# Rotary embedding of a differential attention: the swap of halves by transfers that ScalarE begins, in place of a TensorE product

## The chip, the cores and the metric

The kernel runs on one core of one Trainium2 chip. Its time is the device time of one execution in microseconds (us); three executions are given. Besides them there is one profiled execution, from which all rows below come. Engines are named as in the profile: PE is TensorE's matmul, PEld its weight load, DVE is VectorE, ACT is ScalarE, POOL is GpSimd, SP is SyncE, and SPq is the stream in which SP starts transfers.

## What is computed

Two blocks of two layers each run over 256 tokens of width 1024. The first block's layer projects x by one wide matrix and feeds three branches: a chunked state space scan, a differential attention and a cross attention to 256 memory tokens. The change lies in the differential attention alone, which both layers of the first block have:

```python
def _apply_rope(t, cos, sin):          # t: (batch, tokens, 8 heads, 2, 64)
    half = DIFF_HEAD_DIM // 2
    t1, t2 = tf[..., :half], tf[..., half:]
    return jnp.concatenate([t1 * c - t2 * s, t1 * s + t2 * c], axis=-1)
...
q = _apply_rope(dq.reshape(Bsz, S, DIFF_HEADS, 2, DIFF_HEAD_DIM), cos, sin)
k = _apply_rope(dk.reshape(Bsz, S, DIFF_HEADS, 2, DIFF_HEAD_DIM), cos, sin)
o = _diff_attention(q, k, v, lam)      # softmax of two halves, first minus lam times second
```

So each of q and k becomes `t * cos + swap(t) * sin`, where `swap` exchanges the two halves of 32 of every 64 features and one half has a minus sign.

## The kernel before

Features lie on the 128 partitions and tokens on the free axis, so the swap of halves is a swap of blocks of 32 partitions. All engines run streams written out by hand and are held together by semaphores; there is no scheduler. A weight tile of 1024 x 128 is loaded by SP into a `raw` slot, copied by ACT into `w_hi` (ACT's `split`, L1086), and DVE subtracts to get `w_lo` (DVE's `split`, L1576). PE then makes three products for each piece of 128 rows (L582 to L584 for `proj`, L835 to L837 for `token_tile`, whose output has tokens on the partitions). One such tile has 8 x 3 = 24 products. Their outputs alternate between the banks `ps[0]` and `ps[1]`; ACT's `evac` copies a bank out and counts `gf[0]` or `gf[1]` up, and PE's `bank` waits for that before it writes the bank again.

The attention stage of a layer is four iterations `i` of two heads each, each with 16 tiles (k = 0 to 15). Around the change, with `n` = 0, 1 for the two q tiles and 2, 3 for the two k tiles:

- PE: four `proj` (k = 0 to 3), `token_tile(4)`, then a wait for `att_ready` (the attention output of the iteration before) and four products with the constant matrix `K_ROT` (L847), which swap the halves and put in the sign. They go to `ps[2]` and `ps[3]`. Then `token_tile(5)`, `proj` 6, a wait for `cross_ready` and `qk_ready`, the score products (L858), and `proj` 7 and on.
- ACT: for each n an `evac` into `qk_raw[:, n, :]` and a `split` (4 to 7); then the evac of tile 4, the evac of tile 5, two splits, the evac of tile 6.
- DVE: splits 4 to 7, then for each n `rope_t[:, 0, :]` = rotated x sine (L1895), `rope_t[:, 1, :]` = `qk_raw` x cosine (L1896) and their sum into `qk[:, n, :]` (L1898, counts `qk_ready`), then splits 8 to 10 and the maxima of the scores (L1903).
- SP: loads of weights, held by `lo_ready`, which counts DVE's splits.

`scratch` is the buffer in which `qk_raw`, `qk` and `rope_t` lie, so rows name it.

Of the kernel before, what the change touches and what calls it, by code (L numbers as in the profile page):

```python
# [11 lines left out]
ALU = mybir.AluOpType  # L12
# [52 lines left out]
K_MEAN = K_ONES + P  # L65
K_ROT = K_MEAN + P
K_ROT2 = K_ROT + P
K_COS2 = K_ROT2 + QD
# [4 lines left out]
K_EPS = K_INV + 1  # L73
K_SUB = K_EPS + 3
K_COLS = K_SUB + P

# [46 lines left out]
def constants():  # L123
# [10 lines left out]
    def rot(first, width, n):  # L134
        m = np.zeros((n, n), np.float32)
        h = width // 2
        for s in range(first, n, width):
            for i in range(h):
                m[s + h + i, s + i] = -1.0
                m[s + i, s + h + i] = 1.0  # L140
        return m

    c[:, K_ROT:K_ROT + P] = rot(0, DIFF_DIM, P)
    c[:QD, K_ROT2:K_ROT2 + QD] = np.abs(rot(NOPE, ROPE, QD))
# [16 lines left out]
def build(nc, a):  # L161
    ctx = ExitStack()
    with ctx:
# [3 lines left out]
        def sem(name):  # L167
            return ctx.enter_context(nc.semaphore(name))
# [88 lines left out]
        class Cut:  # L257
# [4 lines left out]
            def __call__(self, n, w):  # L262
# [73 lines left out]
        late_rows_in = sem("late_rows_in")  # L336
        w_dt_in = sem("w_dt_in")
        wr = [sem(f"weights_in{i}") for i in range(RAW + 1)]
        hi_ready = sem("weights_hi_ready")
# [7 lines left out]
                 "y_gated y_squared sq_added ssq_done ssd_sum ssd_rs ssd_ready "  # L347
                 "rot_done qk_ready s_done s_max p_ready mix_ready mix_turned mixT_ready pv_done o_squared osum_done "
                 "o_var o_rsq att_ready dg_tanh cg_tanh cs_done cs_max cp_ready cn_ready "
# [23 lines left out]
        def _(sp):  # L373
            def const_cols(c, n, s):
                sp.dma_start(const[:, c:c + n], a["constants"][:, c:c + n]).then_inc(s, 16)
# [8 lines left out]
            load(pos_in, pos_i, spread(a["positions"][0]))  # L384
            const_cols(K_INV, 4, pos_in)
            for src, dst, s in ((a["mem"][0], mem_tok, mem_in), (a["x"][0], x_tok, x_in)):
# [169 lines left out]
        def _(pe):  # L556
# [14 lines left out]
            def read(T, k):  # L571

                pe.wait_ge(gf[k % 2], T + k // 2 + 2)
# [147 lines left out]
            for l in range(DEPTH):  # L721
# [101 lines left out]
                for i in range(4):  # L823
# [18 lines left out]
                    token_tile(4, 4, 0, x1)  # L842
                    pe.wait_ge(S["att_ready"], N + 1)
                    read(T, 2)
                    read(T, 3)
                    for n in range(4):
                        mm(ps[2 + n // 2][:, (n % 2) * SEQ:(n % 2 + 1) * SEQ], const[:, K_ROT:K_ROT + P], qk_raw[:, n, :],  # L847
                           start=True, stop=True).then_inc(S["rot_done"], 1)
                    token_tile(5, 4, 1, x1)
                    proj(Q, T, 6, 6, x1)  # L850

                    pe.wait_ge(S["cross_ready"], N + 1)
                    pe.wait_ge(S["qk_ready"], N * 4 + 4)
# [227 lines left out]
        def _(act):  # L1081
            def fn(out, in_, f, **kw):
                return act.activation(out, in_, f, **kw)  # L1083
# [9 lines left out]
            def split(Q, p):  # L1093

                slot = slot_of(Q, p)
                if p % 2 == 0:
                    if turning(Q, p):
                        act.wait_ge(wr[slot], RAW_COUNT[2 * Q + p // 2] * UNIT_INC)
                    else:
                        act.wait_ge(wr[slot], (Q + p // PARTS) * UNIT_INC + (1 - RAW_LESS * turned_layers) * UNIT_INC)  # L1100
                copy(w_hi[:, p % PARTS, :, :], raw_at(slot)[:, :, (p % 2) * P:(p % 2 + 1) * P]).then_inc(hi_ready, 1)
# [43 lines left out]
            act.wait_ge(S["angles_ready"], 1)  # L1145
            fn(sinT[:, :], red[:, 0, :], ACT.Sin)
            fn(cosT[:, :], red[:, 1, :], ACT.Sin).then_inc(S["rope_ready"], 1)
# [20 lines left out]
            def dt_weights(l):  # L1168
                act.wait_ge(w_dt_in, 16 * DEPTH)
                copy(w_dt_hi[:, l, :, :], w_dt[:, l, :, :]).then_inc(S["dt_hi_ready"], 1)  # L1170
# [26 lines left out]
            for l in range(DEPTH):  # L1197
# [103 lines left out]
                for i in range(4):  # L1301
# [6 lines left out]
                    if l == i == 0:  # L1308
                        dt_weights(1)
                    for n in range(4):  # L1310
                        evac(n, qk_raw[:, n, :], DIFF_DIM ** -0.5 if n < 2 else 1.0)
                        split(Q, n + 4)
                    for t in range(2):
                        evac(4 + t, v_tok[:, t, :])
# [237 lines left out]
        def _(v):  # L1552
# [6 lines left out]
            def read(T, k):  # L1559

                v.wait_ge(gf[k % 2], T + k // 2 + 2)
# [186 lines left out]
            for l in range(DEPTH):  # L1748
# [139 lines left out]
                for i in range(4):  # L1888
                    Q, T, N = L + i * 4 + B_Q, LH + i * 8 + B_H, l * 4 + i
                    for p in range(4, 8):  # L1890
                        split(Q, p)
                    for n in range(4):
                        v.drain()
                        v.wait_ge(S["rot_done"], N * 4 + 2 * (n // 2) + 2)
                        tt(rope_t[:, 0, :], ps[2 + n // 2][:, (n % 2) * SEQ:(n % 2 + 1) * SEQ], sinT[:, :], ALU.mult)  # L1895
                        tt(rope_t[:, 1, :], qk_raw[:, n, :], cosT[:, :], ALU.mult)  # L1896
                        v.drain()
                        tt(qk[:, n, :], rope_t[:, 0, :], rope_t[:, 1, :], ALU.add).then_inc(S["qk_ready"], 1)  # L1898
                    for p in range(8, 11):
# [314 lines left out]
```

## Time and profile before

| what | value |
|---|---|
| three executions | 2457.79, 2460.84, 2460.07 us; median 2460.07 us |
| profiled execution, first to last instruction | 2461.1 us (no other time of it is listed) |
| PE / DVE / ACT busy | 2406.2 / 1719.8 / 1341.3 us (98 / 70 / 54%) |
| share of PE in the chain that ended last | 78% |
| granted clock of TensorE, mean | 0.992 of full speed |
| transfers | 376.08 MB, 153 GB/s over the span |
| attention stage, layer 0 and layer 1 | about 268 to 498 us and 868 to 1098 us, four iterations of about 57 us each |

A busy share of PE includes overlap: a matmul's row lasts about 0.28 us, but the next one starts 0.12 us after it, so the distance between starts is what a product costs in a full stream. Idle time of an engine is listed with what ended it.

### The profile page before, as it was taken

What the parts mean: (1) busy time and instruction counts of PE and PEld (TensorE: products, weight loads), DVE (VectorE), ACT (ScalarE), POOL (GpSimd) and SP (SyncE); (2) the same over time, 40 slices, a digit from 0 to 9 for tenths busy, and PEclk for the clock granted to TensorE, in tenths of its full rate; (3) what the DMA queues carried; (4) which work ended last, traced back from release to release, by engine and by line L of the source; (5) the groups of instructions that cost most, each with busy time, mean ns of one, the idle gap of its engine ahead of it and who ended that gap; (6) DMA issues with size and microseconds to landing.
All of it is one profiled execution on the core that took longest, in us unless ns stands there. A gap on an engine that the chain in (4) does not pass through costs nothing.

```text
span 2461.1 us, 48297 instructions
## 1 busy us (share of the span) xinstructions
PE 2406.2 (98%) x18906; PEld 2303.5 (94%) x18906; DVE 1719.8 (70%) x2565; ACT 1341.3 (54%) x2355; POOL 90.3 (4%) x101
## 2 busy tenths in 40 slices
PE   9999999999999999999999999999999999999998
PEld 8899999999899999999999997899999999789998
DVE  7888677776888867786766566676566656668665
ACT  6788655544688855563444445454444444555443
POOL 0000000000100000000100010010001001001000
PEclk9999999999899999999999999999999999999999
DMA  7444444455344444445455554345545554434553
GB/s 215 141 151 124 152 155 147 145 171 188 103 148 144 135 141 154 138 145 193 141 172 179 168 153 122 106 141 183 167 159 171 171 171 145 132 109 153 189 179 112
DMA packets 397977, 376.08 MB, mean 153 GB/s; under 512 B 27200, under 2 KB 396014, under 8 KB 397694
## 3 DMA queue, kind: packets, MB, share of 16 engines
q1 hardware_dynamic: 397821, 373.94, 48.2%
q8 instruction: 107, 1.75, 0.3%
q14 instruction: 49, 0.39, 0.1%
HBM read 372.84 MB, written 1.05 MB: 152 GB/s over the span
## 4 chain that ended last, share of the span: by engine, by line
PE 78%; DVE 13%; ACT 3%; DVEq 3%; DMA 2%; issue 1%; SPq 0%; ACTq 0%
PE ps L582 22%; PE ps L584 21%; PE ps L583 21%; DVE scratch L1799 3%; DVE w_lo L1576 2%; DVEq L1798 2%; PE ps L804 2%; PE ps L835 1%; PE ps L836 1%; PE ps L837 1%; ACT w_hi L1086 1%; ACT scratch L1086 1%; DVE xT L1701 1%; DMA raw<-in_ffn_w_up 1%; DVE xT L1698 1%
## 5 line engine op out<-in xcount | busy, mean ns | idle before, releaser
L1576 DVE TENSOR_TENSOR w_lo<-raw,w_hi 128x1024 fp32r<-128x1024 f32 x664 | 812.4, 1229 | 421.2 <-ACT w_hi L1086 419.6
L582 PE MATMUL ps<-x_hi,w_hi 128*128 128x256 f32 (+1 forms) x3664 | 1057.6, 289 | 8.7 <-DVE scratch L2018 3.7
L583 PE MATMUL ps<-x_lo,w_hi 128*128 128x256 f32 (+1 forms) x3664 | 1044.4, 285 | 0.0
L584 PE MATMUL ps<-x_hi,w_lo 128*128 128x256 f32 (+1 forms) x3664 | 1041.4, 284 | 0.0
L1086 ACT ACTIVATE w_hi<-raw 128x1024 fp32r<-128x1024 f32 x664 | 697.9, 1056 | 441.5 <-PE ps L584 358.0
L582 PEld LDWEIGHTS ps<-x_hi,w_hi 128*128 128x128 f32 x3664 | 692.7, 189 | 34.6 <-issue 26.9
L583 PEld LDWEIGHTS ps<-x_lo,w_hi 128*128 128x128 f32 x3664 | 693.8, 189 | 2.0
L584 PEld LDWEIGHTS ps<-x_hi,w_lo 128*128 128x128 f32 x3664 | 695.4, 190 | 0.0
L582 PE MATMUL ps<-big_r,w_hi 128*128 128x272 f32 (+1 forms) x832 | 238.9, 287 | 0.0
L584 PE MATMUL ps<-big_r,w_lo 128*128 128x272 f32 (+1 forms) x832 | 238.1, 286 | 0.0
L1086 ACT ACTIVATE scratch<-ps 128x256 f32<-128x256 f32 (+9 forms) x328 | 122.6, 385 | 172.0 <-PE ps L837 77.4
L583 PE MATMUL ps<-gates_r,w_hi 128*128 128x272 f32 (+1 forms) x704 | 201.3, 286 | 0.0
L583 PE MATMUL ps<-big_r,w_hi 128*128 128x256 f32 (+1 forms) x640 | 180.1, 281 | 0.0
L1083 ACT ACTIVATE scratch<-ps 128x256 f32<-128x256 f32 (+2 forms) x168 | 66.7, 400 | 175.0 <-PE ps L584 160.0
L584 PEld LDWEIGHTS ps<-big_r,w_lo 128*128 128x128 f32 x832 | 156.6, 188 | 0.0
L582 PEld LDWEIGHTS ps<-big_r,w_hi 128*128 128x128 f32 x832 | 156.3, 188 | 0.2
L582 PE MATMUL ps<-scratch_r,w_hi 128*128 128x256 f32 x512 | 145.1, 283 | 2.6 <-DVE scratch L1985 2.6
L584 PE MATMUL ps<-scratch_r,w_lo 128*128 128x256 f32 x512 | 144.9, 283 | 0.0
L583 PEld LDWEIGHTS ps<-gates_r,w_hi 128*128 128x128 f32 x704 | 132.5, 188 | 0.1
L583 PEld LDWEIGHTS ps<-big_r,w_hi 128*128 128x128 f32 x640 | 121.5, 190 | 0.1
L526 POOL TENSOR_TENSOR xT<-xT,norm_bias 128x272 f32<-128x272 f32 (+1 forms) x56 | 52.0, 962 | 1709.4 <-DVE x_lo L1706 1709.4
L1799 DVE SCALAR_TENSOR_TENSOR scratch<-scratch,pa_all 128x256 f32<-128x256 f32 x192 | 93.6, 487 | 23.3 <-ACT scratch L1083 12.0
(304 smaller groups left out, 3095.4 us busy)
## 6 DMA issues: line engine op xcount, KB each, us to landing
raw<-in_w_in SPq DMA_DIRECT2D x184, 512.0 KB, 4.7
raw<-in_ffn_w_up SPq DMA_DIRECT2D x176, 512.0 KB, 4.4
raw<-in_ffn_w_down SPq DMA_DIRECT2D x64, 512.0 KB, 4.3
raw<-in_mix_w_in SPq DMA_DIRECT2D x64, 512.0 KB, 4.6
scratch<-in_w_in SPq DMA_DIRECT2D x40, 512.0 KB, 4.8
raw<-in_w_mem_kv SPq DMA_DIRECT2D x32, 512.0 KB, 4.6
raw<-in_w_br_ssd SPq DMA_DIRECT2D x32, 512.0 KB, 4.1
raw<-in_ffn_w_down SPq DMA_DIRECT2D x32, 384.0 KB, 3.7
```

Source lines behind the costliest of these rows:

```text
L526: m = pool.tensor_tensor(x, x, norm_bias[:, o:o + 1].to_broadcast([P, n]), ALU.add)
L582: mm(out, wh, xh, start=first, stop=False)
L583: mm(out, wh, xl, start=False, stop=False)
L584: return mm(out, wl, xh, start=False, stop=last)
L804: m = mm(b[e * 64:(e + 1) * 64, q], x_dt[:, 2 * d + t, j * 64:(j + 1) * 64], decay[:, j % 4, w], start=(n == 0), stop=(n == 3), skip_group ...
L835: mm(out, xh, wh, start=(j == 0), stop=False)
L836: mm(out, xh, wl, start=False, stop=False)
L1083: return act.activation(out, in_, f, **kw)
L1086: return act.activation(out, in_, ACT.Copy, scale=scale)
L1576: tt(w_lo[:, p % PARTS, :, :], raw_at(slot_of(Q, p))[:, :, (p % 2) * P:(p % 2 + 1) * P], wh_f[:, p % PARTS, :, :], ALU.subtract).then_inc( ...
L1798: v.drain()
L1799: m = stt(c, conv_in[:, j, n:n + SEQ], tap(n), c, ALU.mult, ALU.add)
```

## The change

The product with `K_ROT` and its constant are gone. After the evac and split of n = 1, and again after those of n = 3, ACT starts four transfers, one for each block of 32 partitions, which copy `qk_raw` of the pair of tiles into the other half's partitions of `qk` (32 partitions x 512 values, 64 KB each). DVE works on a pair of tiles at once: cosine product into `rope_t`, a wait for the pair's transfers, sine product in place, sum. The sign is put into the table `sinT`. PE's wait for `att_ready` moves down to the scores.

```diff
-K_ROT = K_MEAN + P
-K_ROT2 = K_ROT + P
+K_ROT2 = K_MEAN + P
...
-K_SUB = K_EPS + 3
+K_SIGN = K_EPS + 3
+K_SUB = K_SIGN + 1
...
-    c[:, K_ROT:K_ROT + P] = rot(0, DIFF_DIM, P)
+    c[:, K_SIGN] = np.where(np.arange(P) % DIFF_DIM < DIFF_DIM // 2, -1.0, 1.0)
...
                     token_tile(4, 4, 0, x1)
-                    pe.wait_ge(S["att_ready"], N + 1)
-                    read(T, 2)
-                    read(T, 3)
-                    for n in range(4):
-                        mm(ps[2 + n // 2][:, (n % 2) * SEQ:(n % 2 + 1) * SEQ], const[:, K_ROT:K_ROT + P], qk_raw[:, n, :],
-                           start=True, stop=True).then_inc(S["rot_done"], 1)
                     token_tile(5, 4, 1, x1)
                     proj(Q, T, 6, 6, x1)
 
+                    pe.wait_ge(S["att_ready"], N + 1)
                     pe.wait_ge(S["cross_ready"], N + 1)
...
-            fn(sinT[:, :], red[:, 0, :], ACT.Sin)
+            fn(sinT[:, :], red[:, 0, :], ACT.Sin, scale=const[:, K_SIGN:K_SIGN + 1])
...
+                    def rotate(pair):
+
+                        t = slice(2 * pair, 2 * pair + 2)
+                        for n in (2 * pair, 2 * pair + 1):
+                            act.wait_ge(gf[n % 2], T + n // 2 + 2)
+                        for r in range(0, P, DIFF_DIM // 2):
+                            to = r ^ (DIFF_DIM // 2)
+                            act.dma_start(qk[to:to + DIFF_DIM // 2, t, :], qk_raw[r:r + DIFF_DIM // 2, t, :]).then_inc(rot_in[pair], 16)
+
                     for n in range(4):
                         evac(n, qk_raw[:, n, :], DIFF_DIM ** -0.5 if n < 2 else 1.0)
                         split(Q, n + 4)
+                        if n % 2:
+                            rotate(n // 2)
...
-                    for n in range(4):
+                    for pair_ in range(2):
+                        t = slice(2 * pair_, 2 * pair_ + 2)
+                        read(T, 2 * pair_)
+                        read(T, 2 * pair_ + 1)
                         v.drain()
-                        v.wait_ge(S["rot_done"], N * 4 + 2 * (n // 2) + 2)
-                        tt(rope_t[:, 0, :], ps[2 + n // 2][:, (n % 2) * SEQ:(n % 2 + 1) * SEQ], sinT[:, :], ALU.mult)
-                        tt(rope_t[:, 1, :], qk_raw[:, n, :], cosT[:, :], ALU.mult)
+                        tt(rope_t, qk_raw[:, t, :], wide(cosT[:, :], 2), ALU.mult)
+                        v.wait_ge(rot_in[pair_], (N + 1) * 4 * 16)
+                        tt(qk[:, t, :], qk[:, t, :], wide(sinT[:, :], 2), ALU.mult)
                         v.drain()
-                        tt(qk[:, n, :], rope_t[:, 0, :], rope_t[:, 1, :], ALU.add).then_inc(S["qk_ready"], 1)
+                        tt(qk[:, t, :], qk[:, t, :], rope_t, ALU.add).then_inc(S["qk_ready"], 2)
```

On PE, in the first iteration of layer 0, this stood between `token_tile(4)` (its last row ahead, into `ps0`) and `token_tile(5)` (into `ps1`):

```order
L837 MATMUL ps0<-w_hi,x_lo 128x256
L847 MATMUL ps2<-scratch,const 128x256 [waits bank_free1,bank_free0,att_ready]
L847 MATMUL ps2<-scratch,const 128x256
L847 MATMUL ps3<-scratch,const 128x256 x2
L835 MATMUL ps1<-w_hi,x_hi 128x256 [waits weights_lo_ready,bank_free1]
```

Now `token_tile(5)` follows at once; the same lines have numbers higher by one there.

```order
L838 MATMUL ps0<-w_hi,x_lo 128x256
L836 MATMUL ps1<-w_hi,x_hi 128x256 [waits weights_lo_ready,bank_free1]
L837 MATMUL ps1<-w_lo,x_hi 128x256
L838 MATMUL ps1<-w_hi,x_lo 128x256
...
L854 MATMUL ps2<-scratch 128x256 [waits qk_ready,cross_ready,att_ready]
L854 MATMUL ps2<-scratch 128x256
```

The four products are gone, and the first score product (L854, before L858) waits for `att_ready` too.

On ACT, at the same place (the evacs write `scratch`, the splits write `w_hi`), the program now has eight transfers in two groups, after the second and after the fourth split; `bank_free0` and `bank_free1` are `gf`, ACT's own evacs.

```order
L1082 ACTIVATE scratch<-ps1 128x256 [waits tile_done]
L1082 ACTIVATE w_hi<-raw 128x1024
L1313 DMA scratch<-scratch 32x512 [waits bank_free1,bank_free0]
L1313 DMA scratch<-scratch 32x512 x3
L1082 ACTIVATE scratch<-ps0 128x256 [waits tile_done]
L1082 ACTIVATE w_hi<-raw 128x1024 [waits weights_in1]
L1082 ACTIVATE scratch<-ps1 128x256 [waits tile_done]
L1082 ACTIVATE w_hi<-raw 128x1024
L1313 DMA scratch<-scratch 32x512 [waits bank_free1,bank_free0]
L1313 DMA scratch<-scratch 32x512 x3
L1082 ACTIVATE scratch<-ps0 128x256 [waits tile_done]
```

All other rows of ACT keep their order; the last row here is the evac of tile 4, which stood right behind the fourth split.

On DVE, between split 7 and split 8, there were twelve operations (these six for q, six like them for k):

```order
L1895 TENSOR_TENSOR scratch<-ps2,sinT 128x256 [waits rot_done]
L1896 TENSOR_TENSOR scratch<-scratch,cosT 128x256
L1898 TENSOR_TENSOR scratch<-scratch 128x256
L1895 TENSOR_TENSOR scratch<-ps2,sinT 128x256 [waits rot_done]
L1896 TENSOR_TENSOR scratch<-scratch,cosT 128x256
L1898 TENSOR_TENSOR scratch<-scratch 128x256
```

Now six stand there, twice as wide, and the waits are for the transfers:

```order
L1904 TENSOR_TENSOR scratch<-scratch,cosT 128x512 [waits bank_free1,bank_free0]
L1906 TENSOR_TENSOR scratch<-scratch,sinT 128x512 [waits q_rotated_in]
L1908 TENSOR_TENSOR scratch<-scratch 128x512
L1904 TENSOR_TENSOR scratch<-scratch,cosT 128x512 [waits bank_free1,bank_free0]
L1906 TENSOR_TENSOR scratch<-scratch,sinT 128x512 [waits k_rotated_in]
L1908 TENSOR_TENSOR scratch<-scratch 128x512
L1583 TENSOR_TENSOR w_lo<-raw,w_hi 128x1024 [waits weights_hi_ready] x3
```

Splits 8 to 10 stand behind them as before (there L1576). On SP only the loads of the constants change: one piece is five columns wide instead of four, and the large one 2064 columns instead of 2192.

## Rows read from the trace of the kernel before

**Rows 1.** The page's part 1: busy time, share, instructions.

```profile
PE 2406.2 (98%) x18906; PEld 2303.5 (94%) x18906; DVE 1719.8 (70%) x2565; ACT 1341.3 (54%) x2355; POOL 90.3 (4%) x101
```

**Rows 2.** Groups by line, PE, 262 to 500 us: busy, mean ns | idle before.

```profile
L582 PE MATMUL ps<-x_hi,w_hi 128*128 128x256 f32 x321 | 92.6, 289 | 0.0
L835 PE MATMUL ps<-w_hi,x_hi 128*128 128x256 f32 x64 | 18.8, 294 | 0.0
L858 PE MATMUL ps<-scratch 64*128 64x256 f32 x64 | 8.4, 395 | 0.0
L847 PE MATMUL ps<-scratch,const 128*128 128x256 f32 x32 | 7.6, 379 | 0.0
```

**Rows 3.** Busy time by window: PE, PEld, DVE, ACT, POOL, PEclk, DMA share, GB/s.

```profile
325.50:382.80 57.30, 57.30 (x452) 55.40 (x451) 42.18 (x63) 31.57 (x61) 0.00 (x0) 1.00 0.48 149
```

**Rows 4.** Timeline of PE around L847, first iteration: start, duration, instruction.

```profile
277.93 0.28 PE L836 MATMUL ps<-w_lo,x_hi 128*128 128x256 f32 x1
278.05 0.28 PE L837 MATMUL ps<-w_hi,x_lo 128*128 128x256 f32 x1
278.17 1.89 PE L847 MATMUL ps<-scratch,const 128*128 128x256 f32 x8
279.70 0.47 PE L835 MATMUL ps<-w_hi,x_hi 128*128 128x256 f32 x1
280.01 0.29 PE L836 MATMUL ps<-w_lo,x_hi 128*128 128x256 f32 x1
```

**Rows 5.** The line L847: min/median/max ns, first and last start.

```profile
L847 PE MATMUL ps<-scratch,const x64: 378/379/379, 278.2 to 1051.0; 128*128 128x256 f32 x64
```

**Rows 6.** Timeline of PE at the scores, first iteration.

```profile
285.66 2.10 PE L858 MATMUL ps<-scratch 64*128 64x256 f32 x16
```

**Rows 7.** Timeline of ACT in the first iteration, with idle before and releaser.

```profile
270.12 1.06 ACT L1086 ACTIVATE w_hi<-raw 128x1024 fp32r<-128x1024 f32 x1
272.64 0.39 ACT L1086 ACTIVATE scratch<-ps 128x256 f32<-128x256 f32 x1 [1.47 <-PE ps L584]
...
275.78 1.05 ACT L1086 ACTIVATE w_hi<-raw 128x1024 fp32r<-128x1024 f32 x1
278.37 0.39 ACT L1086 ACTIVATE scratch<-ps 128x256 f32<-128x256 f32 x1 [1.53 <-PE ps L837]
282.93 0.39 ACT L1086 ACTIVATE scratch<-ps 128x256 f32<-128x256 f32 x1 [4.18 <-PE ps L837]
```

**Rows 8.** Timeline of DVE in the first iteration.

```profile
276.86 1.23 DVE L1576 TENSOR_TENSOR w_lo<-raw,w_hi 128x1024 fp32r<-128x1024 f32 x1 [1.63 <-ACT w_hi L1086]
279.23 0.42 DVE L1895 TENSOR_TENSOR scratch<-ps,sinT 128x256 f32<-128x256 f32 x1 [1.14 <-PE ps L847]
...
284.11 0.42 DVE L1898 TENSOR_TENSOR scratch<-scratch 128x256 f32<-128x256 f32 x1
284.45 2.35 DVE L1576 TENSOR_TENSOR w_lo<-raw,w_hi 128x1024 fp32r<-128x1024 f32 x2
```

**Rows 9.** The line L1991, DVE, operands as wide as the new ones.

```profile
L1991 DVE TENSOR_TENSOR scratch<-scratch x8: 691/692/692, 519.2 to 1188.5; 128x512 f32<-128x512 f32 x8
```

**Rows 10.** The lines L428 and L495, SPq: issue time (ns) of one transfer.

```profile
L428 SPq DMA_DIRECT2D raw<-in_w_mem_kv x32: 367/438/546, 272.5 to 1049.9; - x32
...
L495 SPq DMA_DIRECT2D big<-in_w_uq x48: 372/373/408, 1472.8 to 2160.5; - x48
```

**Rows 11.** The line L495: from issue to landing; six in a row each time.

```profile
DMA to landing us min/median/max: 1.8/2.6/4.6
```

**Rows 12.** Transfers by line: size of one, median us to landing.

```profile
raw<-in_w_mem_kv SPq DMA_DIRECT2D x32, 512.0 KB, 4.6
...
big<-in_w_uq SPq DMA_DIRECT2D x16, 96.0 KB, 2.8
...
big<-in_w_uq SPq DMA_DIRECT2D x32, 16.0 KB, 2.4
```

**Rows 13.** Second iteration: SPq's and PE's timeline.

```profile
332.21 4.14 SPq L428 DMA_DIRECT2D raw<-in_w_mem_kv  x4
...
335.49 1.89 PE L847 MATMUL ps<-scratch,const 128*128 128x256 f32 x8
```

**Rows 14.** Second iteration, busy time by window (columns of rows 3).

```profile
335.00:337.00 2.00, 2.00 (x14) 1.82 (x13) 0.86 (x3) 0.38 (x1) 0.00 (x0) 1.00 0.99 305
337.00:339.00 2.00, 2.00 (x18) 1.97 (x17) 1.76 (x5) 0.00 (x0) 0.00 (x0) 1.00 1.00 348
339.00:341.00 2.00, 2.00 (x20) 2.00 (x19) 1.74 (x6) 0.75 (x2) 0.00 (x0) 1.00 0.44 156
```

More of the change, by code:

```diff
@@ L337, in build @@
         w_dt_in = sem("w_dt_in")
+        rot_in = [sem("q_rotated_in"), sem("k_rotated_in")]
         wr = [sem(f"weights_in{i}") for i in range(RAW + 1)]
@@ L347, in build @@
                  "y_gated y_squared sq_added ssq_done ssd_sum ssd_rs ssd_ready "
-                 "rot_done qk_ready s_done s_max p_ready mix_ready mix_turned mixT_ready pv_done o_squared osum_done "
+                 "qk_ready s_done s_max p_ready mix_ready mix_turned mixT_ready pv_done o_squared osum_done "
                  "o_var o_rsq att_ready dg_tanh cg_tanh cs_done cs_max cp_ready cn_ready "
@@ L384, in _ @@
             load(pos_in, pos_i, spread(a["positions"][0]))
-            const_cols(K_INV, 4, pos_in)
+            const_cols(K_INV, 5, pos_in)
             for src, dst, s in ((a["mem"][0], mem_tok, mem_in), (a["x"][0], x_tok, x_in)):
```

## The prediction

> **What bounds the kernel now.** I read the page's busy times first: PE is busy 98% of the span, the next engine 70% [rows 1]. An average over stages doesn't say who is late in this one, so next came the groups of PE by line in the attention stage of layer 0. The reader is to see the column behind the bar: PE's groups, the rotation's and the scores' among them, show 0.0 us of idle time before them [rows 2]. In an iteration of 57.3 us PE is busy all 57.3, at a granted clock of 1.00 (2.4 GHz), while DVE is busy 42.2 us, ACT 31.6 us and the transfers take 48% [rows 3]. So in this stage the end is set by the length of PE's stream, and whatever PE leaves out comes off the time as long as nothing that PE waits for becomes late. The rest is a question of margins: when the rotated q and k are ready, and when ACT gives the banks back.
>
> **What PE loses.** Four products in fp32 show as eight records with a busy time of 1.89 us, but records overlap, so I take the distance between starts. The last product of tile 4 starts at 278.05, the second of tile 5 at 280.01, 1.96 us apart; in full stream two steps take 2 x 0.12 = 0.24 us (277.93 to 278.05 is one step) [rows 4]. The rotation thus costs 1.96 - 0.24 = 1.72 us of PE's stream, with the slow change to and from fp32 in it. It occurs in four iterations of two layers: 64 records, all of 378 or 379 ns [rows 5]. 8 x 1.72 = **13.8 us**.
>
> **What the scores wait for.** The scores of the first iteration start at 285.66 [rows 6]; 1.72 us earlier is **283.94**. By then DVE must have finished the rotation.
>
> *DVE's work.* Before, it spans 279.23 to 284.45, and it begins 1.14 us after split 7 because it waits for PE [rows 8]. After, it is six operations of 128 x 512. The trace has such an operation with the same engine and buffer at 0.692 us [rows 9]; six are 4.15 us. (Their starts overlap and the drains between them take a little; on the old twelve these cancelled: 12 x 0.42 = 5.04 against 5.22.) Split 7 ends at 276.86 + 1.23 = 278.09 [rows 8], so DVE would finish at 278.09 + 4.15 = 282.24, a margin of 1.7 us, if the transfers have landed. Splits 8 to 10 queue behind; they start earlier than before (282.2 against 284.45), so the work that waits for them isn't late.
>
> *The transfers.* Those of q are started after split 5 (270.12 + 1.06 = 271.18), those of k after split 7 (275.78 + 1.05 = 276.83) [rows 7]. The trace has no transfer begun by ACT and none within the chip. Nearest rows: SP's issue of one takes 0.37 to 0.55 us [rows 10]; small transfers begun six in a row land 1.8 to 4.6 us after issue, 2.6 in the middle [rows 11], and size matters little, 2.4 us for 16 KB and 2.8 for 96 KB [rows 12]; these are 64 KB. The last one of k starts 276.83 + 3 x 0.37 to 0.55 = 277.9 to 278.5 and lands 2.6 us later, at 280.5 to 281.1; lower bound 279.7, upper bound 278.5 + 4.6 = 283.1. After the landing DVE still has a sine product and a sum, 1.38 us. The latest landing that costs nothing is 283.94 - 1.38 = 282.6. So at the middle value there are 1.5 us to spare; at the upper bound the scores start 0.5 us late, 8 x 0.5 = 4 us lost. I take the middle value, since six-in-a-row is just this case. The q transfers start 5.6 us earlier and are out of question.
>
> *ACT's own stream.* Eight issues an iteration, 1.5 to 2.2 us for each four. Behind the first four stand the evac of tile 2, two splits and the evac of tile 3. PE is through tile 2 at about 272.6, ACT's evac starts then with 1.47 us of idle time ahead [rows 7], so up to 0.7 us of delay; PE needs that bank for tile 4, 24 steps of 0.12 ahead of 278.17, at 275.3. Behind the second four stands the evac of tile 4, at 278.37 after 1.53 us of idle; at worst it moves to 279.0. PE needs its bank for tile 6, at 278.17 + 2.88 = 281.05. The evac of tile 5 has 4.18 us of idle ahead [rows 7]. So the issues are covered by ACT's idle time ahead of evacs; if an issue takes longer than (281.05 - 276.83 - 0.39) / 4 = 0.96 us, that cover is gone and PE waits.
>
> The Trainium skill, "DMA: Bandwidth & Descriptors", section "Rules for kernel authors", speaks against the form of this change: transfers under 64 KB pay mostly overhead, and two transfers to disjoint partitions run on the same engines and serialize. The trace agrees with the first part [rows 12]; the second would turn this into the fourth rival below.
>
> *Small parts.* The wait for `att_ready` moves later, and PE had no idle time at it. The scale on the sine's table is one operand of one instruction; the constants' load is 64 KB shorter, at the start. I cost these at 0.
>
> **Sum.** 2461.1 - 13.8 = 2447.3 us for the profiled span. The median of the runs is 1.0 us below that span: 2460.07 - 13.8 = **2446.3 us**.
>
> **Rivals.**
>
> 1. *The k transfers land late behind weights, and part of the gain is lost.* For: in the second iteration SP begins four weight loads from 332.21 on, the rotation's place is 335.49 [rows 13], and the transfer engines are full from 335 to 339 and 44% busy to 341 [rows 14]. If the k transfers stood behind all of that, the weights would be through at 339 + 0.44 x 2 = 339.9, then 256 KB at 348 GB/s take 0.75 us: landing 340.6, rotation done 342.0. Scores are due there 335.49 + 5.77 = 341.26 (5.77 is 283.94 - 278.17): 0.75 us late, 6 us in all. That is **2452 us**. Against: it supposes the worst order, all weights first, though part of these bytes is asked for after ACT's. The Trainium skill, same page, section "Queues, rings and completion order", has each transfer engine take turns between queues a packet at a time, by which ACT's few packets wouldn't stand behind SP's; no run yet shows two queues at once.
>
> 2. *No gain: the wait for the rotated k takes the place of the products.* This needs a landing 1.72 us later than the latest harmless one, 284.3, 5.8 us or more after the last issue. 512 KB transfers take 4.6 us in the middle [rows 12]; these are an eighth as large. **2460 us**, no change.
>
> 3. *Slower: ACT is held up by issuing.* If an issue on ACT takes much longer than on SP, both groups of four delay evacs that PE waits for. Tile 4's bank is needed 275.30 - 271.18 - 0.39 = 3.73 us after split 5, tile 6's 3.83 us after split 7. At a cost of c each, PE loses (4c - 3.73) + (4c - 3.83) against 1.72 gained: it decides at c = 1.16 us. At c = 1.5 it is 4.4 - 1.72 = 2.7 us an iteration, 22 us in all, **2482 us**. For: no row shows what ACT takes, which has compute to run beside. Against: SP's 0.37 to 0.55 us over 80 issues [rows 10].
>
> 4. *Slower: the four transfers go one after another.* Each 2.6 us, the last lands 276.83 + 10.4 = 287.2, rotation done 288.6, 4.7 us late, 3.0 an iteration worse than before: **2484 us**. Against: six in a row would then land up to 15.6 us after issue, and the longest is 4.6 [rows 11].
>
> **Chances.** Gain kept whole or nearly so (2443.5 to 2448.5): 0.62. Rival 1, a part lost (2448.5 to 2455): 0.20. Rival 2: 0.08. Rivals 3 and 4: 0.07 and 0.03. A measurement of this kernel tells about 0.2%, 4.9 us, from no change; so faster has the first two, 0.82, same 0.08, slower 0.10. The range takes in the first two cases, 2443.5 to 2455.0: its lower end is the whole gain and the spread of the three runs, its upper end the transfers behind all weights and half as much again.
>
> **What the profile of the changed kernel would show.** PE: no L847; tile 5's first product 0.12 us after tile 4's last; an iteration of about 55.6 us. PE with no idle time ahead of the scores, and DVE's sine product of k with none or little ahead of it; if PE is idle there and DVE waits on a transfer, rival 1 or 2 holds. ACT's issues near 0.4 to 0.55 us each, its evac of tile 4 less than 1 us later after tile 4's end than before; if PE's idle time stands ahead of tile 4 or tile 6 with ACT as releaser, rival 3 holds. The rest of the kernel should have unchanged lengths; a gain or loss outside the attention stage would make the argument wrong even with a right time.

## The result, and the profile after

| | before | changed |
|---|---|---|
| median of the timed runs | 2460.45 us (2457.79 to 2461.77, 4 runs) | 2443.22 us (2441.08 to 2444.53, 4 runs) |
| profiled span | 2461.1 us | 2441.1 us |
| ratio, 95% interval | | 0.9931 [0.9919, 0.9943] |

The changed kernel is 17.2 us faster (14.0 to 19.9 by the interval), where 13.8 were forecast. The page of the changed kernel, parts 1 and 3; `q10` is the queue of ACT's transfers:

```profile
PE 2391.5 (98%) x18842; PEld 2289.4 (94%) x18842; DVE 1713.4 (70%) x2517; ACT 1339.5 (55%) x2355; POOL 90.2 (4%) x101
...
q10 hardware_dynamic: 3072, 4.20, 0.7%
```

PE has 64 records fewer than in [rows 1], the 64 of L847. Its groups by line in the attention stage of layer 0 still have no idle time ahead, the scores (L854) too, as in [rows 2]:

```profile
L583 PE MATMUL ps<-x_hi,w_hi 128*128 128x256 f32 x324 | 93.5, 289 | 0.0
...
L836 PE MATMUL ps<-w_hi,x_hi 128*128 128x256 f32 x64 | 18.1, 283 | 0.0
...
L854 PE MATMUL ps<-scratch 64*128 64x256 f32 x64 | 8.4, 395 | 0.0
```

Busy time by window (columns of rows 3): the second iteration now has 55.57 us instead of 57.30 [rows 3], all busy.

```profile
323.83:379.40 55.57, 55.57 (x443) 53.88 (x442) 41.79 (x58) 31.38 (x60) 0.00 (x0) 1.00 0.53 164
```

PE's timeline at the seam of tiles 4 and 5 (compare [rows 4]) and at the first scores:

```profile
278.98 0.28 PE L838 MATMUL ps<-w_hi,x_lo 128*128 128x256 f32 x1
279.09 0.28 PE L836 MATMUL ps<-w_hi,x_hi 128*128 128x256 f32 x1
279.21 0.28 PE L837 MATMUL ps<-w_lo,x_hi 128*128 128x256 f32 x1
...
284.88 0.49 PE L854 MATMUL ps<-scratch 64*128 64x256 f32 x2
```

From tile 4's last product to the second of tile 5 are 0.23 us, where there were 1.96 [rows 4]. (This iteration starts 0.93 us later than in the profile of before: tile 4's last product at 278.98 against 278.05. That comes from the start of the program.) ACT's timeline of the same iteration (`ACTq` is its issuing of transfers):

```profile
271.04 1.06 ACT L1082 ACTIVATE w_hi<-raw 128x1024 fp32r<-128x1024 f32 x1
271.23 3.04 ACTq L1313 DMA_DIRECT2D scratch<-scratch  x4
274.32 0.39 ACT L1082 ACTIVATE scratch<-ps 128x256 f32<-128x256 f32 x1 [2.22 <-PE ps L585]
...
276.70 1.05 ACT L1082 ACTIVATE w_hi<-raw 128x1024 fp32r<-128x1024 f32 x1
276.89 2.44 ACTq L1313 DMA_DIRECT2D scratch<-scratch  x4
279.38 0.38 ACT L1082 ACTIVATE scratch<-ps 128x256 f32<-128x256 f32 x1 [1.63 <-PE ps L838]
```

Issuing begins 0.19 us after the split starts, beside it and not behind it, and ends at 279.33; the evac of tile 4 follows at 279.38, 0.40 us after that tile's last product starts. Before, it was 0.32 us (278.05 and 278.37 [rows 4, 7]). So these four issues fill just the time that ACT had idle, and hold the evac of tile 4 up by 0.1 us. The first four took longer, 3.04 us: the evac of tile 2 follows at 274.32, 1.07 us after that tile's last product (273.25), 0.75 us later than by the 0.32 of before, and in the third iteration it comes 1.3 us late (385.74, where ACT was released at 384.42). PE has no idle time at any of these places, so that cost nothing. DVE's timeline, with one row of the second iteration, and what the trace says of ACT's line:

```profile
277.79 1.23 DVE L1583 TENSOR_TENSOR w_lo<-raw,w_hi 128x1024 fp32r<-128x1024 f32 x1 [0.88 <-ACT w_hi L1082]
279.10 0.69 DVE L1904 TENSOR_TENSOR scratch<-scratch,cosT 128x512 f32<-128x512 f32 x1
...
282.62 0.69 DVE L1908 TENSOR_TENSOR scratch<-scratch 128x512 f32<-128x512 f32 x1
...
337.86 0.69 DVE L1906 TENSOR_TENSOR scratch<-scratch,sinT 128x512 f32<-128x512 f32 x1 [0.28 <-DMA scratch<-scratch]
```

```profile
L1313 ACTq DMA_DIRECT2D scratch<-scratch x64: 514/613/1691, 271.2 to 1036.9; - x64
...
  DVE scratch L1906: 0.7, 2
...
DMA to landing us min/median/max: 1.9/2.3/4.3
```

The rotation is done at 283.31, 1.6 us ahead of the scores. DVE waited for the transfers twice in eight iterations, 0.7 us together, and the scores never waited for DVE.

**Where the 17 us are.** The 18,842 matmul records that both kernels have (the rotation's left out) can be set against each other in order, and the distances between the starts of the same two products compared. Times in us; "again" is a second profile of the same kernel, and the last columns are experiments told of below:

| stretch (start in before) | before | again | changed | again | products_out | code_kept | code_moved | dve_kept | constants_kept |
|---|---|---|---|---|---|---|---|---|---|
| attention, layer 0 (277.22) | 231.73 | 231.74 | 224.94 | 224.94 | 224.94 | 227.58 | 234.60 | 224.94 | 224.93 |
| attention, layer 1 (876.39) | 219.39 | 219.38 | 212.59 | 212.57 | 212.57 | 215.90 | 222.20 | 212.58 | 212.57 |
| state space scan, layer 1 (678.66) | 197.73 | 197.71 | 198.75 | 198.75 | 198.76 | 198.78 | 197.69 | 197.73 | 198.76 |
| start of the feed-forward (1205.81) | 43.88 | 44.04 | 40.96 | 40.99 | 40.89 | 42.53 | 40.72 | 40.86 | 40.92 |
| behind it (1249.69) | 206.04 | 205.70 | 204.90 | 205.02 | 204.96 | 205.81 | 204.92 | 204.88 | 204.85 |
| a later feed-forward's start (2066.28) | 15.03 | 15.53 | 13.45 | 13.65 | 13.55 | 14.95 | 13.83 | 13.52 | 13.51 |

The attention stage gives 6.79 + 6.80 = 13.6 us, 1.70 at each of the eight places. Outside it the scan loses 1.0 and three stretches of the feed-forward gain 2.9 + 1.1 + 1.6 = 5.6. The sum is 18.2 us, of the 20.0 by which the profiled spans differ. The stretches not shown are equal within 0.4 us, apart from two with pieces at a granted clock of half speed (1.2 GHz), which move from run to run in both kernels: the start of the program, where the changed kernel is 0.9 us longer, and the stretch ahead of the scan, where it is 2.3 us shorter. PE's list of waits shows the feed-forward's part; first before, then changed (total us, times, longest):

```profile
PE ps L582 <- DVE scratch L2018: 3.7, 4, 2.1
...
PE ps L582 <- ACT scratch L1086: 2.3, 2, 1.4
```

```profile
PE ps L583 <- DVE scratch L2028: 1.1, 3, 0.6
```

The wait of 2.1 us lies in the first of the three stretches, the two for ACT (0.9 and 1.4 us) in the second and third; the changed kernel's list has none for ACT there. The first stretch holds a piece at half speed too, in both profiles of before and in none of the changed kernel; 1.4 us behind the end of the wait, by window (columns of rows 3):

```profile
1236.20:1239.60 3.40, 3.40 (x17) 3.40 (x16) 2.65 (x3) 1.16 (x2) 0.00 (x0) 0.50 0.26 57
```

So the 2.9 us of this stretch are not the wait alone.

### The profile page after: what moved, and what is told of

Read it like the earlier page. It is cut to its first block, busy times and chain, and to the rows that moved or that the text cites. A ratio compares the mean times of both kernels' runs of the same rounds, so it can differ in the third digit from the quotient of the medians.

```text
span 2441.1 us, 48177 instructions
## 1 busy us (share of the span) xinstructions
PE 2391.5 (98%) x18842; PEld 2289.4 (94%) x18842; DVE 1713.4 (70%) x2517; ACT 1339.5 (55%) x2355; POOL 90.2 (4%) x101
## 3 DMA queue, kind: packets, MB, share of 16 engines
q8 instruction: 106, 1.74, 0.3%
HBM read 372.77 MB, written 1.05 MB: 153 GB/s over the span
## 4 chain that ended last, share of the span: by engine, by line
PE 79%; DVE 12%; ACT 3%; DVEq 3%; issue 1%; SPq 1%; DMA 1%; ACTq 0%
PE ps L583 22%; PE ps L585 21%; PE ps L584 21%; DVE scratch L1806 3%; DVE w_lo L1583 3%; DVEq L1805 2%; PE ps L805 2%; PE ps L836 1%; PE ps L837 1%; PE ps L838 1%; ACT scratch L1082 1%; ACT w_hi L1082 1%; PE ps L854 1%; PE ps L612 1%; PE ps L614 1%
```

## The experiments

The attention stage's gain is not in doubt. In dispute is the second gain. Theory A: it is scatter between runs. Theory B: it belongs to the change, by the transfers, by the constants or by something else that has become shorter. Theory C, a form of B, came out of the trace: TensorE's instructions seem to arrive in loads of 16 KB on a queue of their own (`q8`, kind "instruction": 106 packets, 1.74 MB in the changed kernel), and the shorter stream shifts where these loads fall. The second question was what the transfers cost, and how much room they have.

### The same kernels again

No edit. before_again:

> The kernel before, unchanged, timed against itself. In the two profiles the eight places of the rotation account for 13.7 us of PE's stream; the profiled spans differ by 20.0 us and the medians by 17.2. Theory A (all that the change does is the 13.7 us, and the rest is scatter of single executions): this run is within 2 us of the kernel before, and its new profile has other waits at the starts of the feed-forwards than the first one. Theory B (a second gain of some 3.5 us comes with the change, at the starts of the feed-forwards): the median is the same, and the new profile repeats the PE waits of 2.1, 1.1 and 1.6 us there.

after_again:

> The changed kernel again, with more executions. Theory A: with more executions of both kernels the difference comes down to 13 to 15 us (ratio 0.9940 to 0.9947). Theory B: it stays at 16.5 to 18 us (ratio 0.9927 to 0.9933), and the new profile has the short waits at the starts of the feed-forwards again.

Measured: before 2459.84 us (ratio 0.9997 [0.9988, 1.0006]), changed 2443.73 (0.993 [0.9916, 0.9943]). The table's stretches repeat within 0.5 us, and the sum of its differences is 18.2 us again. Theory A falls.

### Without the transfers, and with them added

products_out is the changed kernel without the 64 transfers; VectorE reads `qk_raw` in place, so the swap of halves is left out:

```diff
-                            act.dma_start(qk[to:to + DIFF_DIM // 2, t, :], qk_raw[r:r + DIFF_DIM // 2, t, :]).then_inc(rot_in[pair], 16)
...
-                        v.wait_ge(rot_in[pair_], (N + 1) * 4 * 16)
-                        tt(qk[:, t, :], qk[:, t, :], wide(sinT[:, :], 2), ALU.mult)
+                        tt(qk[:, t, :], qk_raw[:, t, :], wide(sinT[:, :], 2), ALU.mult)
```

> The changed kernel without its 64 transfers: the swap of halves is left out (the sine product reads the unswapped q and k), PE, DVE and the rest are as in the changed kernel. If the transfers cost nothing (the prediction's middle value): the same time as the changed kernel within 1 us. If part of the gain is still lost to them: faster than the changed kernel by that part. If the transfers bring the extra 3.4 us (by moving later weight loads): slower than the changed kernel by about that.

transfers_added is the kernel before, products kept, with the 64 transfers begun at the same places of ACT's program into free rows of other buffers, and VectorE's wait for them:

```diff
+                            act.dma_start((y_diff, y_cross)[pair][to:to + DIFF_DIM // 2, 6:8, :], qk_raw[r:r + DIFF_DIM // 2, t, :]).then_inc(rot_in[pair], 16)
...
+                        if n % 2 == 0:
+                            v.wait_ge(rot_in[n // 2], (N + 1) * 4 * 16)
```

> The kernel before with the 64 transfers of the changed kernel added, into rows of the output buffers that are free at the time, with DVE's wait for them; the TensorE products stay. If transfers are covered: the same as before within 1 us, PE with no new idle time in the attention stage. By rival 3 (ScalarE held up by issuing): slower by up to 20 us, PE idle ahead of tiles 4 and 6. By theory B with the transfers as cause: faster by about 3.4 us.

Measured: products_out 2444.52 us (0.9936 [0.9923, 0.995]), and its stretches in the table are those of the changed kernel within 0.1 us. So the transfers in place cost nothing and are not the source of the second gain. transfers_added 2462.71 (1.001 [1.0001, 1.0019]), about 2.1 us slower. Its lists of waits, VectorE's and PE's, put nearly all of it at one place, the second iteration of layer 1, where one transfer landed 5.9 us after issue:

```profile
DVE scratch L1909 <- DMA big<-scratch: 4.8, 3, 3.0
```

```profile
PE ps L859 <- DVE scratch L1912: 1.9, 1, 1.9
```

So a late landing does reach PE when it exceeds the room; in the changed kernel none did. In this run three groups of k transfers landed late, 4.5 to 5.9 us after the last issue, against 2.1 to 2.5 for the other five; each of the three, and none of the five, had a `q8` load begin while it was under way (at 340.40, 451.88 and 934.68 us).

### TensorE's code put back, and moved

The products stand in the trace as 64 records of PE and 64 of PEld; with eight waits that is 136 instructions of TensorE, 17 in each iteration. In most stretches some 250 such records lie between the starts of two loads of `q8`, while the other engines' counts between two loads vary several times over; that is why the queue is taken for TensorE's. So the change shifts the later loads by about half their distance. code_kept is the changed kernel with 17 semaphore increments where the products stood; code_moved is the kernel before, products kept, with the same increments added:

```diff
+                    for n in range(17):
+                        pe.sem_inc(filler, 1)
```

> The changed kernel with 17 semaphore increments per iteration (136 in all, on a semaphore that nobody reads) in TensorE's stream where the products stood, so that TensorE's code has the length that it had before. Theory C: TensorE's code comes in 16 KB loads, one every 256 instructions or so; the change makes the code 8.5 KB shorter, so the loads behind the attention stage fall half a block elsewhere, and no longer into the weight loads at the starts of the feed-forwards; that is the second gain. Then here the waits there return: some 3 us slower than the changed kernel, 2446 to 2448 us, plus what the increments cost. Theory B' (it comes from VectorE's shorter stream, the constants or anything else): the same as the changed kernel, about 2443.5 us, plus the cost of the increments.

> The kernel before, products and all, with 17 increments per iteration added to TensorE's stream: its code is 8.5 KB longer, which puts the later code loads about where the changed kernel has them (16 KB a block, so 8.5 more is nearly 8.5 less). Theory C: some 3 us faster than before, 2457 to 2458 us, less what the increments cost, without any part of the change. Theory B': the same as before or slower by the increments.

Measured: code_kept 2453.67 us (0.9972 [0.9962, 0.9983]), 10.5 over the changed kernel. By the table the increments themselves cost 2.6 + 3.3 = 5.9 us in the attention stage, and the feed-forward's three stretches give back 1.6 + 0.9 + 1.5 = 4.0 of the second gain. In the first of them the wait is back at its full 2.1 us, but the piece at half speed behind it is not; that is the likely reason why 1.6 of the 2.9 us return and not all. code_moved 2461.7 us (1.0004 [0.9995, 1.0013]): the increments cost 2.9 + 2.8 = 5.7, and the three stretches get 3.2 + 1.1 + 1.2 = 5.5 us shorter, with every product still there. The second gain is thus had without the change. PE's list of waits, code_kept and then code_moved, has the long wait back in the one and gone in the other (the row with "issue" is idle time that nothing else explains, once in each iteration, where the increments stand):

```profile
PE ps L584 <- DVE scratch L2031: 3.4, 4, 2.1
```

```profile
PE ps L583 <- issue: 3.7, 8, 0.6
...
PE ps L583 <- DVE scratch L2021: 1.5, 3, 0.8
```

How a code load of 16 KB can cost PE 2 us is seen in the transfers' view around the feed-forward's first weights. Each number of the GB/s row is 0.25 us. Before, 1224 to 1234 us:

```profile
GB/s 0 0 0 0 0 0 0 0 16 57 37 213 438 365 365 365 352 356 365 369 356 336 78 8 25 25 25 25 25 25 25 12 33 57 70 242 381 385 381 385
...
q8 instruction: 1, 0.02, 1.2%
```

Changed, the same transfer, 1207 to 1217 us:

```profile
GB/s 0 0 0 0 0 0 0 0 0 0 0 0 0 0 0 0 0 0 0 0 8 102 61 246 360 385 377 389 373 381 385 389 385 275 70 8 0 0 0 0
...
q1 hardware_dynamic: 1056, 1.05, 30.8%
```

Before, the weights come in at about 365 GB/s to 1229.5, and then for 2 us there is a tail at 25 GB/s, about a sixteenth: it looks as if one of the sixteen transfer engines, on which the load of code lay (it begins at 1227.24), still worked off its share. The trace does not tell the engines apart, so this reading is not shown directly. After, there is no `q8` line in the window and no tail; that load falls at about 1206, in a quiet stretch, where the view of 1205 to 1207 has nothing else. ACT's split begins 0.4 us behind the end of the tail (1232.44 and 1232.0), so the tail sets the landing. ACT's timeline, before and changed:

```profile
1232.44 1.06 ACT L1086 ACTIVATE w_hi<-raw 128x1024 fp32r<-128x1024 f32 x1 [3.72 <-DMA raw<-in_ffn_w_up]
```

```profile
1216.38 1.06 ACT L1082 ACTIVATE w_hi<-raw 128x1024 fp32r<-128x1024 f32 x1 [1.61 <-DMA raw<-in_ffn_w_up]
```

ACT waits 3.72 us for the weights before and 1.61 after, and behind ACT stand DVE and PE. The place of the load goes with the wait in every trace: counted from the start of the stretch, a `q8` load begins 20.5 to 21.5 us in for both profiles of before, transfers_added and code_kept, which have PE's wait of 2.1 to 2.8 us; in the eight other traces one begins at 13.0 to 14.1 us and the next not before 32, and that wait is 0.3 us or none. The size of a load agrees with the Trainium skill, "Runtime: NRT & Kernel Launch", section "Terms", which has an engine's instruction memory refilled in 16 KiB blocks.

### VectorE's code, and the constants

dve_kept is the changed kernel with eight increments on VectorE behind each iteration's rotation, so that its later stream is as long as before; constants_kept is the changed kernel with the removed constant's 128 columns put back as zeros:

```diff
+                    for n in range(8):
+                        v.sem_inc(filler, 1)
```

```diff
-K_ROT2 = K_MEAN + P
+K_ROT2 = K_MEAN + 2 * P
```

> The changed kernel with eight semaphore increments on VectorE in each of the eight iterations, behind the sum of k, so that its later stream has as many instructions as before. It asks where the 1.0 us comes from that the state space scan of layer 1 is longer in every run of the changed kernel (198.75 us against 197.7). If VectorE's shorter code is the cause: 197.7 in that stage, the start of the first feed-forward short as in the changed kernel (41.0 us, it belongs to TensorE's code), and about 2442.2 us in all, which no measurement can tell from the changed kernel. If it is not: 198.75, and 2443.2 us.

> The changed kernel with the 128 columns of the removed constant put back as zeros, so that the constants' load and the buffers' addresses are nearly those of before. If addresses or the load have a part in the second gain or in the 1.0 us of layer 1's scan, the starts of the feed-forward go back towards 43.9, 206.0 and 15.0 us or the scan to 197.7. If TensorE's code alone sets the starts, they stay at 41.0, 204.9 and 13.5 us; then the total is that of the changed kernel.

Measured: dve_kept 2442.48 us (0.9933 [0.9917, 0.995]); its scan is back at 197.73, the feed-forward stays short. constants_kept, one run, 2443.94; scan 198.76, feed-forward short. The longer scan thus goes with VectorE's shorter stream, not with the constants or addresses. PE's list of waits from 740 to 960 us, changed and then dve_kept:

```profile
PE ps L805 <- DVE big L1852: 2.6, 2, 1.5
```

```profile
PE ps L806 <- DVE big L1853: 2.2, 2, 1.1
```

Over the table's stretches dve_kept is the shortest, 894.5 us against 895.6 for the changed kernel; by the times its 0.7 us can't be told from nothing.

### The k transfers begun later

k_after_tile4 and k_after_tile5 are the changed kernel with the four transfers of k begun behind the evac of tile 4, or of tile 5, instead of ahead of tile 4's:

```diff
-                        if n % 2:
-                            rotate(n // 2)
+                        if n == 1:
+                            rotate(0)
...
+                        if t == 0:
+                            rotate(1)
```

(`t == 1` in the second.)

> The changed kernel with the four k transfers started one evac later (behind that of tile 4). In the profile after, the last k packet ends 4.4 us before the scores start (3.4 in the second iteration of a layer), of which VectorE needs 1.4 to 1.5 for the sine product and the sum. The start moves by 2.6 us. If the margin is what that says (3.0 and 1.9 us): TensorE idle ahead of the scores 0 us in three iterations, up to 0.7 us in the second; 0 to 1.5 us slower than the changed kernel in all. By the prediction's own margin (1.5 us): 1.1 us an iteration, 9 us slower.

> The changed kernel with the four k transfers started behind the evac of tile 5, 5.3 us later than in the change. By the margins of the profile after: TensorE idle 2.3 to 3.4 us ahead of the scores in each iteration, some 19 to 23 us slower than the changed kernel, 2463 to 2467 us, so that rival 2's wait eats more than the whole gain. If the wait is hidden in another way: like the changed kernel.

Measured: k_after_tile4 2480.72 us (2470.74 to 2486.98; 1.009 [1.0075, 1.0105]), k_after_tile5 2474.72 (2473.19 to 2478.09; 1.0055 [1.0041, 1.0068]). Both are slower than the kernel before, and the earlier place was far off what was expected. Of k_after_tile4, the waits of DVE and of PE, and the landing:

```profile
DVE scratch L1908 <- DMA scratch<-scratch: 34.6, 8, 4.9
```

```profile
PE ps L854 <- DVE scratch L1910: 23.7, 8, 3.5
```

```profile
DMA to landing us min/median/max: 1.9/3.8/5.6
```

Its second iteration, timelines of ACT, SP, DVE and PE:

```profile
339.62 2.45 ACTq L1313 DMA_DIRECT2D scratch<-scratch  x4
...
336.09 4.14 SPq L429 DMA_DIRECT2D raw<-in_w_mem_kv  x4
...
339.31 0.92 SPq L429 DMA_DIRECT2D raw<-in_w_mem_kv  x2
...
347.07 0.69 DVE L1908 TENSOR_TENSOR scratch<-scratch,sinT 128x512 f32<-128x512 f32 x1 [4.86 <-DMA scratch<-scratch]
...
348.68 0.67 PE L854 MATMUL ps<-scratch 64*128 64x256 f32 x3 [3.46 <-DVE scratch L1910]
```

SP's four weight loads of 512 KB are two pairs, which the first row merges; the second row is the second pair alone, in a window from 339.2 us. It begins 0.3 us ahead of ACT's k transfers, as a pair of weight loads does at all eight places of this run. In the changed kernel the second pair begins 2.1 us behind the first of ACT's transfers (334.66 and 332.52), and only the first pair is ahead of them (331.44). Against the evac of tile 4 the k transfers start 2.6 us later than in the changed kernel (0.06 us behind it, where 335.02 - 332.52 = 2.50 us ahead), and DVE's sine product comes 4.7 us later (7.51 against 2.84 us behind it). The transfers' queues from 342 to 344 and from 344 to 345 us show who gets through: 545 packets of weights against 57 of k, then 92 against 111.

```profile
q1 hardware_dynamic: 545, 0.54, 86.5%
q10 hardware_dynamic: 57, 0.08, 11.0%
...
q10 hardware_dynamic: 111, 0.15, 45.6%
q1 hardware_dynamic: 92, 0.08, 28.1%
```

So k's packets do get in between, but most pass only when the weights run out. That is the mechanism of the prediction's rival 1, at a larger price than it gave: PE waits 2.7 to 3.5 us at each place, where 0.75 was reckoned. A second price stands behind the wait, in the windows (the granted clock is the third number from the end):

```profile
345.00:348.68 3.68, 0.22 (x2) 0.05 (x2) 1.53 (x3) 2.49 (x3) 0.00 (x0) 1.00 0.05 13
348.68:353.00 4.32, 4.32 (x22) 3.57 (x23) 4.32 (x5) 0.66 (x3) 0.00 (x0) 0.60 0.20 33
```

After the 3.46 us in which PE did nothing, it gets a mean clock of 0.60, mostly 1.2 GHz. There are three such pieces of 3.4 us in this run (from 287.9, 349.4 and 895.5 us), 1.7 us lost in each: 23.7 + 5.1 = 28.8 us, against a difference of the spans of 27.7. The profiled run is the fastest of the five. Of the slower ones there is no trace, but the mean granted clock of each is listed: 0.992 for the profiled one (2468.8 us from first to last instruction), 0.985 for the slowest (2485.1). By an estimate from these, the slowest lost 0.015 x 2485.1 = 37.3 us to the clock and the profiled one 0.008 x 2468.8 = 19.8, 17.5 us apart; the spans differ by 16.3, and the other three come out within 2.5 us in the same way. So the spread is the clock's. k_after_tile5 has 24.1 us of the same wait, not far from the 19 to 23 that were expected, and six pieces, 24.1 + 10.2 = 34.3 against 35.1 of its span. Its cause is another one: the last k transfer lands 2.0 us after its issue at all eight places, so these transfers are not held up by weights but begun too late. Which of the two places is worse the medians do not tell, as the profiled spans stand in the other order (2468.8 and 2476.2 us).

## Why the prediction was right or wrong

- **What bounds the kernel** was right: PE's idle time in the attention stage is 0.0 before and after.
- **What PE loses** was right: 1.72 us a place were forecast, 1.70 measured, and 13.6 of 13.8 in all. The eight records start 0.216 us apart [rows 4, 5], 1.73 us in all, so no "slow change to and from fp32" shows beside them.
- **DVE's work.** Right in size (0.69 us each). With the drains the six took 279.10 to 283.31, 4.2 us; they began 1.0 us later than forecast because the whole iteration lay 0.93 us later. Scores were due at 283.94 and started at 284.88, with the same 0.93.
- **The transfers.** Landing 2.3 us in the middle and 4.3 at most, against 2.6 and 4.6. The room was forecast as 1.5 us for the first iteration; there DVE, not the transfers, came last, 1.6 us ahead of the scores. In the second iteration the last k transfer landed 3.5 us after its issue instead of 2.1. That iteration begins k's sine product at 337.86 after a wait and the scores at 340.51 (as read in PE's timeline); sine and sum take 1.45 us (337.86 to 338.62 + 0.69), so 340.51 - 339.31 = 1.2 us were left after the wait.
- **ACT's own stream.** Two sizes were off. An issue takes 0.61 us in the middle, not 0.37 to 0.55; and issuing starts beside the split, not behind it. They cancel: the four end at 279.33, 2.63 us after split 7's start (276.70), where 2.5 to 3.3 were forecast (1.05 for the split and 1.5 to 2.2 for the issues), and the evac of tile 4 is 0.1 us late. The evac of tile 2 was 0.75 us late in the first iteration and 1.3 in the third, where up to 0.7 was forecast, without cost to PE. At 0.61 the point where rival 3 decides, 1.16 us, was far.
- **Small parts, at 0**: this is the step that failed. "The rest of the kernel should have unchanged lengths" was not so. The missing term is the length of the instruction streams: TensorE's being 136 shorter saves 5.6 us at the feed-forward's starts (4.0 return with the instructions in code_kept; 1.4 of the rest lie in the stretch with the piece at half speed), VectorE's being shorter costs 1.0 us in the scan. By the prediction's own sign, a gain outside the attention stage, the argument was wrong here whatever the time. The median fell 0.3 us below the range, whose lower end was the whole gain of the attention stage and the spread of the runs, with nothing for what lies outside it. That 0.3 us is chance, as the repeat's median, 2443.73, lies inside; the 4.6 us net outside the attention stage are not.
- **Rival 1** cost nothing in the changed kernel, where it shows only as DVE's two waits of 0.7 us together; k_after_tile4 shows it at its full price. **Rival 2** is excluded by PE's 0.0 ahead of L854, **rival 3** by the evacs that cost PE nothing, **rival 4** by products_out, which without transfers is no faster, and by the landings: the four of k in the first iteration land within 1.6 us (279.22 to 280.78), not 2.6 us after one another.

What stays open: which load of VectorE's code meets what in the scan; and why the clock falls after a wait of PE in some places and executions and not in others.

## What to carry to other kernels

Where one engine's stream is full, an operation taken out of it is worth the distance between starts, and a swap of partitions can go to transfers for nothing if they are begun ahead of the large loads and land before they are needed; begun 2.6 us later, just behind a pair of loads, the same transfers cost 27.7 us in the profiled run, more than the change had saved. A change of some hundred instructions also shifts when later code is loaded, which here was worth about a third as much as the gain in the edited stage, far from the edit; keep a repeat with filler instructions at hand before crediting such a gain to the mechanism. Compare the whole traces piece by piece, since a right total of the edited stage says nothing of the rest.

## What the runs showed of the hardware

- A 512 KB weight load on which a 16 KB load of code fell ended in a tail at 25 GB/s for 2 us, where the same load without it, at about the same 365 to 385 GB/s, had none; ACT waited 3.72 us for it instead of 1.61.
- ACT begins to issue transfers 0.19 us after an instruction ahead of it has started, while that still runs; an issue takes 0.51 to 1.69 us, 0.61 in the middle, against SP's 0.37 to 0.55 [rows 10]. The next ACTIVATE came behind the issues, 0.05 us after the last (279.33 and 279.38).
- A semaphore increment in TensorE's full stream cost 5.9 / 136 = 0.04 us (code_kept; 5.7 / 136 in code_moved).
- On-chip transfers of 64 KB landed in 1.9 to 4.3 us in the changed kernel, 2.3 in the middle; begun 0.3 us behind a pair of 512 KB loads (k_after_tile4), those of k took up to 5.6.
- After PE had waited 2.7 to 3.6 us ahead of the scores in a full stream, the granted clock fell to 1.2 GHz for a piece of 3.4 us at 3 of 8 places in k_after_tile4 and 6 of 8 in k_after_tile5; each piece cost about 1.7 us.
